# LayerNorm statistics during the gated convolution: channel sums in fp32 on GpSimd in place of per-channel products on TensorE

## What was changed

The two chains that run during m1 get their sums from GpSimd. For each tile GpSimd adds the 8 fp32 chunks of `hr` up by halves (8 to 4, 4 to 2, 2 to 1, then a constant), writes bf16, and later does the same with the 8 squares, which ScalarE now writes in fp32; TensorE runs one product for the mean and one for the square. GpSimd's sums stand in its queue between the loads of the weights, after loads 0, 1, 3, 5, 6 and 7 of the half. The first statistics come 11 steps after the chain's start; before, it had 1 step, with the first step put off to the third unit. VectorE's casts fall away in these chains. The four squares of chunks 4 to 7 wait for the mean's sum, since they overwrite its scratch.

```diff
-SUMMED = ((0, 1), (1, 0), (2, 1), (3, 0))
+SUMMED = ((0, 1), (1, 0), (2, 1), (3, 0), (1, 1), (2, 0))
+SUMMED_BY_POOL = ((1, 1), (2, 0))
+POOL_SUMS = {0: (0, "m"), 1: (0, "q"), 3: (1, "m"), 5: (1, "q"), 6: (2, "m"), 7: (2, "q")}
...
+    def lead_of(it, lead):
+
+        return 11 if it.by_pool else 4 if it.summed else lead + 1
...
         def ln_stats(it):
             n = it.n
             if it.summed:
-                pe.wait_ge(*at("zsum", it.key, "m"))
+                pe.wait_ge(*at(*zsum_ready(it, "m")))
...
-                pe.wait_ge(*at("zsum", it.key, "q"))
+                pe.wait_ge(*at(*zsum_ready(it, "q")))
...
         def ln_chain(items, lead=0):
-            for _ in range(4 if items[0].summed else lead + 1):
+            for _ in range(lead_of(items[0], lead)):
                 yield
...
-        bg.begin(ln_chain(main_chain(1, 1)), base=3)
+        bg.begin(ln_chain(main_chain(1, 1)))
         m1(0)
-        bg.begin(ln_chain(main_chain(2, 0)), base=3)
+        bg.begin(ln_chain(main_chain(2, 0)))
         m1(1)
...
             if items[0].summed:
                 yield
+                rest = lead_of(items[0], lead) - 2
                 for c in range(4):
                     square(items[0], c)
-                yield
+                for _ in range(rest // 2):
+                    yield
                 for c in range(4, 8):
                     square(items[0], c)
-                yield
-                yield
+                for _ in range(rest - rest // 2 + 1):
+                    yield
...
-                        k2 = k if not it.summed or k < 2 else k - 2 if k in (4, 5) else 4
+                        k2 = k if not it.summed or it.by_pool or k < 2 else k - 2 if k in (4, 5) else 4
...
-            if items[0].summed:
+            if items[0].by_pool:
+                for _ in range(lead_of(items[0], lead)):
+                    yield
+            elif items[0].summed:
                 yield
                 channel_sums(items[0], "m")
...
+        def channel_sums(it, part, last):
+
+            n = it.n
+            if part == "m":
+                pool.wait_ge(*at(*ln_source(it, 7)))
+                pool.tensor_tensor(out=zsq[:, 4:8, 0:n], in0=hr[:, 0:4, it.a:it.b], in1=hr[:, 4:8, it.a:it.b], op=ALU.add) \
+                    .then_inc(*done("zadd_pool", it.key, "m", 4))
+                pool.wait_ge(*at("zadd_pool", it.key, "m", 4))
+                pool.tensor_tensor(out=zsq[:, 4:6, 0:n], in0=zsq[:, 4:6, 0:n], in1=zsq[:, 6:8, 0:n], op=ALU.add) \
+                    .then_inc(*done("zadd_pool", it.key, "m", 2))
+                pool.wait_ge(*at("zadd_pool", it.key, "m", 2))
+                pool.tensor_tensor(out=zsq[:, 4, 0:n], in0=zsq[:, 4, 0:n], in1=zsq[:, 5, 0:n], op=ALU.add) \
+                    .then_inc(*done("zadd_pool", it.key, "m", 1))
+                pool.wait_ge(*at("zadd_pool", it.key, "m", 1))
+                if last:
+                    pool.wait_ge(*at("stat", last.key, "m"))
+                pool.tensor_scalar(out=zsum[:, 0, 0:n], in0=zsq[:, 4, 0:n], scalar1=dcol("ccs", 7 * it.i), scalar2=None, op0=ALU.add) \
+                    .then_inc(*done("zsum_pool", it.key, "m"))
+            else:
+                pool.wait_ge(*at("sq", it.key, 7))
+                pool.tensor_tensor(out=zsq[:, 0:4, 0:n], in0=zsq[:, 0:4, 0:n], in1=zsq[:, 4:8, 0:n], op=ALU.add) \
+                    .then_inc(*done("zadd_pool", it.key, "q", 4))
+                pool.wait_ge(*at("zadd_pool", it.key, "q", 4))
+                pool.tensor_tensor(out=zsq[:, 0:2, 0:n], in0=zsq[:, 0:2, 0:n], in1=zsq[:, 2:4, 0:n], op=ALU.add) \
+                    .then_inc(*done("zadd_pool", it.key, "q", 2))
+                pool.wait_ge(*at("zadd_pool", it.key, "q", 2))
+                if last:
+                    pool.wait_ge(*at("stat", last.key, "e"))
+                pool.tensor_tensor(out=zsum[:, 1, 0:n], in0=zsq[:, 0, 0:n], in1=zsq[:, 1, 0:n], op=ALU.add).then_inc(*done("zsum_pool", it.key, "q"))
+
         def m1(h):
...
-            for ii in range(4):
-                for k in range(3):
-                    load_a(a0 + 3 * ii + k + 3)
+            chain = main_chain(1, 1) if h == 0 else main_chain(2, 0)
+            for k in range(12):
+                load_a(a0 + k + 3)
+                if k in POOL_SUMS:
+                    x, part = POOL_SUMS[k]
+                    channel_sums(chain[x], part, chain[x - 1] if x else None)
```

More of the change, by code:

```diff
@@ L358, in __init__ @@
             self.i = 0
-            self.summed = False
+            self.summed = self.by_pool = False
         def add(self, c):
@@ L373, in main_ln @@
         it.i, it.a, it.b, it.t = i, a, b, t
+        it.by_pool = (i, t) in [(i, 3 * h + x) for i, h in SUMMED_BY_POOL for x in range(3)]
         it.summed = (i, t) in [(i, 3 * h + x) for i, h in SUMMED for x in range(3)]
@@ L401, in cast_by_act, with zsum_ready @@
         return it.i == 0 and it.t < 3 and c % 2 == 1
+    def zsum_ready(it, part):
+        return ("zsum_pool" if it.by_pool else "zsum", it.key, part)
+    def lead_of(it, lead):
+        return 11 if it.by_pool else 4 if it.summed else lead + 1
     def pool_sum_ready(g, t):
@@ L756, in square @@
                 if c == 4:
-                    act.wait_ge(*at("zsum", it.key, "m"))
+                    act.wait_ge(*at(*zsum_ready(it, "m")))
                 act.activation(out=zsq[:, c, 0:it.n], in_=it.src(c), func=AF.Square, bias=it.add(c)) \
@@ L1134, in ln_chain @@
                     if q + 1 < len(items) and it.summed:
-                        if k in (2, 7):
+                        if k in (2, 7) and not it.by_pool:
                             channel_sums(items[q + 1], "m" if k == 2 else "q")
```

## The program it belongs to

```python
def layer_norm(x, g, b):
    x32 = x.astype(jnp.float32)
    mu = jnp.mean(x32, axis=-1, keepdims=True)
    var = jnp.mean(jnp.square(x32 - mu), axis=-1, keepdims=True)
    return (x32 - mu) * lax.rsqrt(var + LN_EPS) * g + b

def mixer_c(x, w_in, b_in, conv_w, conv_b, w_out, b_out):
    h = x @ w_in + b_in                                   # (B, L, 3*D_C), D_C = 1024
    bg, cg, v = jnp.split(h, 3, axis=-1)
    y = bg * dwconv(cg * v, conv_w, conv_b)               # width 3
    return y @ w_out + b_out

def conv_glu(x, w_up, b_up, conv_w, conv_b, w_down, b_down):
    h = x @ w_up + b_up                                   # 2 * 2816
    g, v = jnp.split(h, 2, axis=-1)
    g = dwconv(g, conv_w, conv_b)
    return (jax.nn.silu(g) * v) @ w_down + b_down
...
    for i in range(DEPTH):
        m = mixer_ab(...) if i % 2 == 0 else mixer_c(...)
        h = layer_norm(DEEPNORM_ALPHA * h + m, mix_ln_g[i], mix_ln_b[i])
        f = conv_glu(h, ...)
        h = layer_norm(DEEPNORM_ALPHA * h + f, ffn_ln_g[i], ffn_ln_b[i])
```

## The kernel as it stood

| what | value |
|---|---|
| time, median of 3 runs | 1475.77 us |
| the profiled execution: its own time, span | 1475.26 us, 1473.7 us |
| TensorE (PE) busy, whole span | 1384.7 us (94%) |
| VectorE (DVE), ScalarE (ACT), GpSimd (POOL) busy | 956.1, 781.1, 164.1 us |
| m1 (734 to 963 us): PE, DVE, ACT, POOL busy of 229 us | 221.56, 169.97, 109.00, 21.29 us |
| granted TensorE clock in that stretch | 0.99 of full speed |
| chain that ended last, share of the span | PE 72%, DVE 14%, ACT 5% |

### Profiler output for the unedited kernel

The page is one execution under the profiler, slowest core; times in us unless marked ns, Lnnn a source line. Parts: engine busy times, 40 slices in busy tenths (PEclk is TensorE's granted clock), DMA queues, the critical chain, the costliest instruction groups (busy, mean ns, idle before and its releaser), DMA issues.

```text
span 1473.7 us, 25459 instructions; the slowest of 8 cores (1466.9 to 1473.7 us)
## 1 busy us (share of the span) xinstructions
PE 1384.7 (94%) x9666; PEld 934.5 (63%) x9666; DVE 956.1 (65%) x1607; ACT 781.1 (53%) x1378; POOL 164.1 (11%) x284
## 2 busy tenths in 40 slices
PE   4999579999999999999899999999999999999996
PEld 2667346666666666666566666666666666666676
DVE  4555568687832587862378768758876237979656
ACT  1445565877720577850155345338786008676345
POOL 2000111111100111110001110111111001121100
PEclk9999899999999999999999999999999999999998
DMA  9464233744445344445424543534445454575423
GB/s 139 54 118 143 70 104 49 117 82 72 72 68 79 50 78 78 74 78 79 73 44 65 79 72 58 79 66 80 78 72 86 71 88 75 95 129 106 80 47 78
DMA packets 76964, 118.88 MB, mean 81 GB/s; under 512 B 5520, under 2 KB 40128, under 8 KB 76848
## 3 DMA queue, kind: packets, MB, share of 16 engines
q0 software_dynamic: 59696, 99.82, 42.7%
q1 hardware_dynamic: 17152, 17.44, 5.0%
HBM read 200.21 MB, written 8.39 MB: 142 GB/s over the span
## 4 chain that ended last, share of the span: by engine, by line
PE 72%; DVE 14%; ACT 5%; issue 4%; SPq 3%; DMA 2%; POOL 0%; DVEq 0%; ACTq 0%; POOLq 0%
PE ps L431 50%; PE ps L648 15%; DVE hr L1101 3%; SPq L1592 3%; PE ps L688 2%; DVE hr L1104 2%; DMA hb<-xT 2%; PE ps L554 1%; PE ps L494 1%; DVE arena L1325 1%; DVE cb L1336 1%; DVE cb L1398 1%; DVE arena L1391 1%; ACT cb L972 1%; DVE arena L1408 1%
## 5 line engine op out<-in xcount | busy, mean ns | idle before, releaser
L431 PE MATMUL ps<-hb,ringA 128*128 128x344 bf16 (+9 forms) x5952 | 878.7, 310 | 45.0 <-DMA hb<-xT 21.1
L431 PEld LDWEIGHTS ps<-hb,ringA 128*128 128x128 bf16 x5952 | 584.1, 98 | 334.7 <-issue 50.8
L781 ACT ACTIVATE hb<-hr,PT 128x344 bf16<-128x344 f32 (+6 forms) x144 | 96.4, 672 | 289.8 <-DVE hr L1104 289.7
L648 PE MATMUL ps<-arena,ringB 128*128 128x344 bf16 (+5 forms) x1584 | 231.5, 307 | 1.4 <-DVE hr L1349 0.9
L911 ACT ACTIVATE gb<-ps,PT 128x344 bf16<-128x344 f32 (+5 forms) x264 | 144.4, 547 | 165.9 <-PE ps L431 157.3
L648 PEld LDWEIGHTS ps<-arena,ringB 128*128 128x128 bf16 x1584 | 153.0, 97 | 78.9 <-issue 3.0
L1456 POOL DMA_DIRECT2D ringA<-wA x130 | 92.9, 715 | 756.2 <-PE ps L431 592.3
L1349 DVE SCALAR_TENSOR_TENSOR hr<-hr,DT,ps 128x344 f32<-128x344 f32 (+5 forms) x72 | 40.4, 568 | 152.1 <-PE ps L648 152.1
L1336 DVE SCALAR_TENSOR_TENSOR cb<-gb,PT,cb 128x1017 f32<-128x1017 bf16 (+3 forms) x60 | 77.1, 1285 | 75.3 <-ACT cb L914 75.3
L1325 DVE SCALAR_TENSOR_TENSOR arena<-ps,PT,cb 128x330 bf16<-128x330 f32 (+3 forms) x180 | 94.8, 568 | 47.4 <-PE ps L431 37.6
L914 ACT ACTIVATE cb<-ps,DT,PT 128x330 f32<-128x330 f32 (+3 forms) x180 | 114.0, 634 | 0.0
(11 more groups left out here) (141 smaller groups left out, 1244.3 us busy)
## 6 DMA issues: line engine op xcount, KB each, us to landing
ringA<-wA POOLq DMA_DIRECT2D x130, 512.0 KB, 6.5
ringB<-wB POOLq DMA_DIRECT2D x27, 704.0 KB, 8.1
hb<-xT POOLq DMA_DIRECT2D x6, 688.0 KB, 33.4
hr<-xT SPq DMA_DIRECT2D x2, 2064.0 KB, 8.8
hr<-xT POOLq DMA_DIRECT2D x3, 1376.0 KB, 15.5
outT<-hr SPq DMA_DIRECT2D x2, 1376.0 KB, 6.6
hb<-wB POOLq DMA_DIRECT2D x10, 256.0 KB, 9.0
hr<-hr SPq DMA_DIRECT2D x64, 32.2 KB, 2.9
```

The costliest lines, as they stand in the source:

```text
L431: mm = pe.matmul(ps[b][:, 0:n], lhs(k), rhs(k), start=(k == 0), stop=(k == nk - 1))
L648: mm = pe.matmul(ps[where[e]][:, 0:b - a], ringB[:, (B0[s, h] + oc) % RB, k, :], hid[:, k, a - lo:b - lo], start=(k == 0), stop=(k == NFC ...
L781: act.activation(out=hb[:, c, it.a:it.b], in_=it.src(c), func=AF.Identity, bias=pcol(bname, off + c), scale=pcol(gname, off + c)) \
```

## Forecast, written ahead of the run

TensorE was taken to bound the gated convolution, busy 221.56 of 229 us. From 1475.8 us, 12.4 for statistics products and 3 for waits were subtracted, giving about 1460 us, range 1453 to 1469.

## On the chip

The kernel now needs 0.61% more time.

The changed kernel takes 1485.39 us, median of 7 runs, against 1475.77 us; the ratio is 1.0061, with a 95% interval from 1.0047 to 1.0075. It is slower by 9.0 us (0.0061 of 1475.77), where a gain of 16 us was forecast. The ratio leaves out the slow runs, two of seven after and one of seven before, so it is not the quotient of the two medians.

What follows compares the result with a forecast made beforehand.

Steps and rivals of the forecast that it cites:

- the products taken off TensorE: Gated convolution, six tiles: 14 of 16 statistics products per tile go, 2.07 us each time, 12.4 us saved.
- waits for VectorE, which were to get shorter: TensorE's waits for VectorE's evictions shortly before statistics: about 3 of some 6 us taken back.
- 5.9 us were forecast for one: Each GpSimd sum, two per tile: 2408 elements per partition at 2.4 ns, the rate of its widest copy.
- VectorE lighter: VectorE's casts go and the first squares spread out, so TensorE's waits for evictions shrink by about 3 us.
- The strongest way to the other side: GpSimd adds take 12 us a sum; TensorE waits 3 to 5 us per tile; about 1487 us; slower by over 2%: 0.03.
- the forecast rate: GpSimd's adds run at its widest copy's rate, 2.4 ns an element.
- beside VectorE's own reads: In the slower case, GpSimd's two-input adds beside VectorE's reads take twice the copy's rate, 12 us a sum.

## Looking back

### Why the forecast gain became a loss

About 1460 us were forecast, 1453 to 1469, and 1485.39 us were measured: the products taken off TensorE were worth what was forecast, and waits for VectorE, which were to get shorter, grew by more.

**The main cause: GpSimd's adds stop VectorE's taps.** The taps are VectorE's instructions for the convolution, and each reads two SBUF tiles. The 32 of them took 41.2 us before and 57.5 us after; one that met an add of 3.10 us took 3.17 us in place of 1.28. With the same kernel adding 8 columns in place of some 344, every tap took 1.28 or 1.30 us again, TensorE's waits at the evictions (VectorE's reads of finished products, which free TensorE's banks in PSUM) fell from 13.2 to 0.2 us, and the kernel was 14.3 us faster than the change. With adds of 344 columns put into the kernel before, unread by anyone, it lost 21.7 us; there most of VectorE's extra time, 18.8 of 23.6 us, fell on its casts to bf16, which the change does not have, and 4.8 us on the taps. The Trainium skill, "SBUF — State Buffer", section "SBUF: two separate sides", says that GpSimd and VectorE share a pair of ports under an exclusive lock, held for the whole instruction, against VectorE's two-port modes and its instructions with two SBUF inputs. The trace agrees for GpSimd's two-input adds: 14 taps on each core ended 1.06 to 1.11 us behind the end of the add that they met, and instructions with one operand in PSUM kept their 0.57 us. It does not agree for GpSimd's one-input step: two taps on each core that began in the middle of one kept their 1.28 and 1.30 us.

**The second cause: the chain's later start.** The first statistics went from the 3rd to the 11th unit of the stage's own work, to leave GpSimd time. This delay alone, put into the kernel before, cost 6.3 us; with the adds cut to 8 columns, taking five of the eight units back gave 5.5 us. The last LayerNorm steps of VectorE, pairs of 0.56 and 0.50 us, now fell between its last six evictions of gates, for which the output projection waits: 4.02 and 2.85 us after, 0.71 and 0.57 us before.

**What was right.** The forecast had 12.4 us for the statistics products that TensorE is spared. Those of the six tiles held it 13.9 us before and 1.9 us after, 12.1 us less; with adds of 8 columns and the chain started at the 6th unit, so nearly without the two causes, the kernel ran 10.8 us faster than before. GpSimd's sums were sized nearly right too: 5.9 us were forecast for one, the first sum for a mean took 6.8 us, and the first one of squares, which met taps, 7.3 us. They came in time, since TensorE waited for none of them, and no row shows it waiting for a weight load.

**The step that failed: "VectorE lighter".** The prediction took away VectorE's casts and left everything else on it at its old length; hence 3 of some 6 us of TensorE's waits were to come back. VectorE's busy time in the stage rose from 178.57 to 180.94 us, and TensorE's waits for it from 7.4 to 20.0 us. Nothing was charged on VectorE's side for GpSimd's adds, though the instructions that meet them, the taps, come in pairs right ahead of evictions for which TensorE waits.

**Two terms that were put at nothing.** The chain's end was never followed to the output projection: the prediction checked only whether the first sums would be in time at the 11th unit. And the products that stay were left at their old length, though the granted clock fell to 0.50 behind five of the eight waits (those of 2.79, 4.02, 2.51, 3.25 and 2.85 us).

**The strongest way to the other side** that the prediction named, adds at twice the rate of GpSimd's copy so that TensorE waits for the sums and the weights come late, was put at 1487 us (its own terms, 25 us lost for 12.4 won, make 1488). That this is close to the 1485.39 us measured is luck, since neither happened. The adds kept the forecast rate but for those that met a tap (688 elements in 2.43 us instead of 1.64), and nobody waited for them. The words "beside VectorE's own reads" stood in the prediction, but only as a price on GpSimd's side. The thing to ask was not only how long GpSimd takes but what VectorE does meanwhile.

**The account of the stage**, from the two profiles, 246.88 to 257.77 us: statistics products 12.1 us less, waits for VectorE 12.6 us more, and 10.4 us more that neither holds (10.9 + 12.1 - 12.6). These are the products that stayed: TensorE's busy time fell by only 1.7 us (239.44 to 237.75) where 12.1 us of products went. The mean granted clock fits that, 0.99 before and 0.95 after: 0.05 of 257.77 us less 0.01 of 246.88 us is about 10 us, with some 2 us open for the rounding. So in this kernel the added waits cost nearly twice their length, once as waits and again in the products behind them.

### What to carry to other kernels

Before work is moved to GpSimd, list what VectorE runs beside it: instructions with two SBUF inputs were held up until a two-input add of GpSimd was over (a tap of 1.28 us took up to 3.17 us), and fp32-to-bf16 casts were held up too (394 ns became 1011), while those that read an operand from PSUM were not. So GpSimd's adds want to be in stretches without such instructions. Cutting the same amount of adding into shorter pieces was no way out by itself: adds of about 1 us each, put into the kernel before, still cost 21.7 us. When a background chain is delayed to give a slower engine time, follow its end as well as its start: eight units of delay cost 6.3 us here, at the stage's end and not where the sums were made.

### What the runs showed of the hardware that was not expected

The clock's part. Windows of the changed kernel around the first output projection, where TensorE idled until 832.71 (us, busy us by engine, granted clock as the number behind POOL):

```profile
830.00:832.00 2.00, 0.00 (x0) 0.00 (x0) 2.00 (x6) 0.67 (x1) 0.00 (x0) 1.00 0.87 101
832.00:834.00 2.00, 1.29 (x6) 0.78 (x7) 2.00 (x5) 1.28 (x2) 0.00 (x0) 0.76 1.07 161
834.00:836.00 2.00, 2.00 (x9) 1.08 (x8) 2.00 (x5) 1.05 (x3) 0.00 (x0) 0.50 0.46 83
836.00:838.00 2.00, 2.00 (x14) 1.29 (x13) 0.68 (x2) 0.36 (x1) 0.00 (x0) 0.89 0.01 1
838.00:840.00 2.00, 2.00 (x16) 1.31 (x15) 1.15 (x2) 0.00 (x0) 0.00 (x0) 1.00 0.00 0
```

Behind a wait of 4.02 us the granted clock is 0.50, that is 1.2 GHz of 2.4, and 9 products start in 2 us where 16 do later. The same happened behind a wait of 2.79 us (0.50 from 782 to 784 us), but behind one of 3.36 us, at 807.28, the clock stayed at 1.00: the length of the wait alone did not decide it. With the unread adds in the kernel before, two waits of 3.12 us left the clock at 1.00, and waits of 3.18 and 3.19 us were followed by stretches at 0.52 and 0.68. Waits of 1.2 to 1.9 us, as the kernel before has them, left no such mark: the stretches that hold them (770 to 830 and 891 to 952 us) were granted 1.00. So a wait for VectorE that grows from 1.5 to 3 us can cost more than its growth.
